# SwiGLU activations worked out, transposed and copied in two halves through two PSUM banks

## What was changed

DVE does each of its three steps twice, for two halves of the columns: half 0 is columns 0 and 1 of every four, half 1 columns 2 and 3 (`pair_cols`), so that each half holds what two of the transposes need. It now waits for `up_done`, `gate_min_ready` and `sig_ready` ahead of the first step. Transposes 0 and 1 go to `M_BANK`, 2 and 3 to `G_BANK`, which is free by then. PE waits for each half of `h` and transposes it; ACT copies each half (128 by 256 elements) in an instruction of its own; the down product of unit 4 is issued in two pieces of four calls (eight matmuls in the trace), each after its copy. The counts in the waits are adapted, and the second pass follows the same banks.

```
+        def pair_cols(t, c):
+            return t.rearrange("p (q k) -> p q k", k=4)[:, :, 2 * c:2 * c + 2]
...
-                    act.wait_ge(h_t_done, i * BODY + (j + 1))
-                    nc.scalar.activation(h_t, M_BANK[:, :].rearrange("p (c n) -> p c n", c=4), ACT.Copy) \
-                      .then_inc(misc_read, 1)
+                    for piece in range(2):
+                        act.wait_ge(h_t_done, i * (2 * BODY) + (2 * j + piece + 1))
+                        nc.scalar.activation(h_t[:, 2 * piece:2 * piece + 2],
+                                             (M_BANK, G_BANK)[piece][:, 0:S].rearrange("p (c n) -> p c n", c=2),
+                                             ACT.Copy).then_inc(misc_read, 1)
...
                     dve.wait_ge(up_done, i * BODY + (j + 1))
-                    chain(nc.vector.tensor_scalar(up_c, U_BANK[:, :], SWIGLU_LIMIT, -SWIGLU_LIMIT,
-                                                  ALU.min, ALU.max), 1)
                     dve.wait_ge(gate_min_ready, i * BODY + (j + 1))
-                    chain(nc.vector.scalar_tensor_tensor(out=up_c, in0=up_c, scalar=1.0, in1=gate_min,
-                                                         op0=ALU.add, op1=ALU.mult), 2)
                     dve.wait_ge(sig_ready, i * BODY + (j + 1))
-                    nc.vector.tensor_tensor(h, up_c, sig, ALU.mult).then_inc(h_ready, 1)
+                    for c in range(2):
+                        up, gm, sg, hc = (pair_cols(a, c) for a in (up_c, gate_min, sig, h))
+                        chain(nc.vector.tensor_scalar(up, pair_cols(U_BANK[:, :], c), SWIGLU_LIMIT, -SWIGLU_LIMIT,
+                                                      ALU.min, ALU.max), 1 + 2 * c)
+                        chain(nc.vector.scalar_tensor_tensor(out=up, in0=up, scalar=1.0, in1=gm,
+                                                             op0=ALU.add, op1=ALU.mult), 2 + 2 * c)
+                        nc.vector.tensor_tensor(hc, up, sg, ALU.mult).then_inc(h_ready, 1)
...
-                    pe.wait_ge(h_ready, i * BODY + (j + 1))
-                    pe.wait_ge(misc_read, i * (3 * BODY) + (3 * j + 3))
-                    transpose_hidden().then_inc(h_t_done, 1)
-
-                    pe.wait_ge(misc_read, i * (3 * BODY) + (3 * j + 4))
-                    for k in range(2):
-                        unit_landed(4 + k)
-                        stream(Y_BANK, hidden_t, tiles(4 + k), 4 * k, k == 0, k == 1) \
-                            .then_inc(pe_unit_used, 1)
+                    pe.wait_ge(misc_read, i * (4 * BODY) + (4 * j + 3))
+                    for c in range(2):
+                        pe.wait_ge(h_ready, i * (2 * BODY) + (2 * j + c + 1))
+                        transpose_hidden(2 * c, 2).then_inc(h_t_done, 1)
+
+                    unit_landed(4)
+                    for c in range(2):
+                        pe.wait_ge(misc_read, i * (4 * BODY) + (4 * j + 4 + c))
+                        last = stream(Y_BANK, hidden_t, tiles(4), 0, c == 0, False, 2 * c, 2)
+                    last.then_inc(pe_unit_used, 1)
+                    unit_landed(5)
+                    stream(Y_BANK, hidden_t, tiles(5), 4, False, True).then_inc(pe_unit_used, 1)
```

More of the change, by code:

```diff
@@ L653, in _ @@
                         act.wait_ge(ovf_pe, e * (6 * CHUNKS) + (6 * n + 5))
-                        nc.scalar.activation(h_t, M_BANK[:, :].rearrange("p (c n) -> p c n", c=4), ACT.Copy) \
-                          .then_inc(ovf_act, 1)
+                        for piece in range(2):
+                            last = nc.scalar.activation(h_t[:, 2 * piece:2 * piece + 2], (M_BANK, G_BANK)[piece][:, 0:S]
+                                                        .rearrange("p (c n) -> p c n", c=2), ACT.Copy)
+                        last.then_inc(ovf_act, 1)
             for t in range(NT):
@@ L887, in _ @@
             base = counts[moe_chain.name]
-            own = 3
+            own = 5
             with dve.Fori(0, TURNS) as i:
@@ L1245, in transpose_scatter, with stream @@
                 return last
-            def stream(dst, lhs, tiles, k0, first, last_one):
-                for k in range(4):
+            def stream(dst, lhs, tiles, k0, first, last_one, start=0, count=4):
+                for k in range(start, start + count):
                     for hf in range(2):
@@ L1252, in stream @@
                                                 tiles[k][:, hf * HALF:(hf + 1) * HALF],
-                                                start=first and k == 0, stop=last_one and k == 3)
+                                                start=first and k == start, stop=last_one and k == 3)
                 return last
@@ L1267, in hidden_t, with transpose_hidden @@
                 return h_t[:, kt % 4, (kt // 4) * CAP:(kt // 4 + 1) * CAP]
-            def transpose_hidden():
-                for k in range(4):
-                    last = nc.tensor.transpose(M_BANK[:, k * P:(k + 1) * P], h[:, feature_cols(k)], ident)
+            def transpose_hidden(start=0, count=4):
+                for k in range(start, start + count):
+                    last = nc.tensor.transpose((M_BANK, G_BANK)[k // 2][:, (k % 2) * P:(k % 2 + 1) * P],
+                                               h[:, feature_cols(k)], ident)
                 return last
@@ L1310, in turn @@
                         if k == 0:
-                            pe.wait_ge(misc_read, i * (3 * BODY) + (3 * j + 1))
+                            pe.wait_ge(misc_read, i * (4 * BODY) + (4 * j + 1))
                         stream(G_BANK, lambda kt: x_sel[:, b, kt, :], tiles(k), 4 * k, k == 0, False) \
@@ L1319, in turn @@
                     pe.wait_ge(scatter_ready, i * BODY + (j + 1))
-                    pe.wait_ge(misc_read, i * (3 * BODY) + (3 * j + 2))
+                    pe.wait_ge(misc_read, i * (4 * BODY) + (4 * j + 2))
                     transpose_scatter().then_inc(scatter_t_done, 1)
```

## The computation

```
def clamped_swiglu_expert(xb, wg, bg, wu, bu, wd, bd):
    g = xb @ wg + bg
    up = xb @ wu + bu
    g = jnp.minimum(g, SWIGLU_LIMIT)
    up = jnp.clip(up, -SWIGLU_LIMIT, SWIGLU_LIMIT)
    h = g * jax.nn.sigmoid(SWIGLU_ALPHA * g) * (up + 1.0)
    return h @ wd + bd
```

## The kernel as it stood

| | us |
|---|---|
| median of 3 runs | 1262.95 (1262.59 to 1267.22) |
| profiled execution, device time | 1264.48 |
| its span, first to last instruction | 1262.7 |
| PE busy | 1158.5 |
| DVE busy | 317.8 |
| ACT busy | 157.0 |
| loads from memory | 460.44 MB, 365 GB/s over the span |

### One profiled run, no edit

The page is one execution under the profiler, slowest core; times in us unless marked ns, Lnnn a source line. Parts: engine busy times, 40 slices in busy tenths (PEclk is TensorE's granted clock), DMA queues, the critical chain, the costliest instruction groups (busy, mean ns, idle before and its releaser), DMA issues.

```text
span 1262.7 us, 15020 instructions
## 1 busy us (share of the span) xinstructions
PE 1158.5 (92%) x6351; PEld 525.3 (42%) x6351; DVE 317.8 (25%) x584; ACT 157.0 (12%) x261; POOL 23.0 (2%) x30
## 2 busy tenths in 40 slices
PE   4899999988999999999999999999999999999995
PEld 4786877643333333333333333333333333333331
DVE  5467543382111111111111111111111111111113
ACT  1101333032001100110110001001100110011100
POOL 0000400010000000000000000000000000000000
PEclk9999999988999999999999999999999999999998
DMA  9958748657899999999999999999999999999950
GB/s 319 381 174 319 265 174 324 246 215 273 345 392 411 409 425 425 420 418 425 426 416 417 423 428 420 419 423 425 413 424 420 420 415 425 421 424 418 424 237 35
DMA packets 58166, 461.91 MB, mean 366 GB/s; under 512 B 6518, under 2 KB 8182, under 8 KB 33434
## 3 DMA queue, kind: packets, MB, share of 16 engines
q1 hardware_dynamic: 53896, 458.32, 88.6%
q10 hardware_dynamic: 4242, 3.19, 0.9%
HBM read 460.44 MB, written 1.05 MB: 365 GB/s over the span
## 4 chain that ended last, share of the span: by engine, by line
PE 86%; DVE 8%; ACT 2%; DMA 2%; issue 1%; SPq 1%; DVEq 0%
PE bank L1251 57%; PE bank L1087 9%; PE bank L1236 5%; PE bank L1277 3%; DMA ring<-w_ada 2%; PE bank L1183 2%; PE bank L1271 2%; DVE acc_region L909 2%; DVE acc_region L906 2%; DVE feat_region L912 2%; PE bank L1169 2%; PE bank L1079 2%; ACT feat_region L637 2%; PE bank L1258 1%; PE bank L1243 1%
## 5 line engine op out<-in xcount | busy, mean ns | idle before, releaser
L1251 PE MATMUL bank<-ring,feat_region 128*64 128x512 f32 x3040 | 721.7, 626 | 23.8 <-ACT feat_region L637 23.0
L1251 PEld LDWEIGHTS bank<-ring,feat_region 128*64 128x64 f32 x3040 | 217.6, 143 | 452.3 <-issue 435.3
L1087 PE MATMUL bank<-feat_region,ring 128*128 128x256 f32 x512 | 114.9, 384 | 1.4 <-ACT feat_region L486 1.4
L1087 PEld LDWEIGHTS bank<-feat_region,ring 128*128 128x128 f32 x512 | 97.9, 192 | 19.3 <-issue 5.9
L914 DVE TENSOR_TENSOR gate_region<-bank,row_region 128x512 f32<-128x512 f32 x32 | 22.1, 692 | 318.7 <-PE bank L1251 318.7
L896 DVE TENSOR_SCALAR gate_region<-bank 128x512 f32<-128x512 f32 x32 | 22.1, 692 | 269.4 <-PE bank L1258 269.4
L906 DVE TENSOR_SCALAR acc_region<-bank 128x512 f32<-128x512 f32 x32 | 22.1, 691 | 221.5 <-PE bank L1258 221.5
L1277 PE MATMUL bank<-gate_region,ln_tok 64*128 64x512 f32 x264 | 74.2, 640 | 0.8 <-DVE gate_region L914 0.8
L629 ACT ACTIVATE feat_region<-bank 128x512 f32<-128x512 f32 x32 | 19.1, 597 | 418.1 <-PE bank L1236 418.1
L1236 PEld LDWEIGHTS bank<-row_region,gate_region 128*128 128x128 bf16 x1584 | 56.3, 118 | 26.3 <-issue 26.0
L1271 PE MATMUL bank<-const,feat_region 128*128 128x128 f32 x128 | 23.9, 309 | 39.8 <-DVE feat_region L912 39.8
(11 more groups left out here) (190 smaller groups left out, 541.5 us busy)
## 6 DMA issues: line engine op xcount, KB each, us to landing
ring<-w_gate SPq DMA_DIRECT2D x64, 2048.0 KB, 9.8
ring<-w_down SPq DMA_DIRECT2D x64, 2048.0 KB, 12.7
ring<-w_up SPq DMA_DIRECT2D x62, 2048.0 KB, 12.1
ring<-w_ada SPq DMA_DIRECT2D x12, 2048.0 KB, 15.8
ring<-w_in SPq DMA_DIRECT2D x9, 2048.0 KB, 11.7
ring<-w_o SPq DMA_DIRECT2D x2, 2048.0 KB, 9.9
ring<-w_pool_out SPq DMA_DIRECT2D x1, 2048.0 KB, 9.9
row_region<-w_up SPq DMA_DIRECT2D x1, 1536.0 KB, 9.7
```

Of the source, the lines that this page charges most:

```text
L1087: last = nc.tensor.matmul(dst[:, q * S:(q + 1) * S], w[:, k, f * P:(f + 1) * P], u_t[:, k, :], start=k == 0, stop=k == KT - 1)
L1251: last = nc.tensor.matmul(dst[hf * CAP:(hf + 1) * CAP, :], lhs(k0 + k), tiles[k][:, hf * HALF:(hf + 1) * HALF], start=first and k == 0, st ...
```

## On the chip

Run time went down by 3.2%.

The changed kernel takes 1223.33 us (median of 4 runs, 1221.3 to 1225.04), the kernel before, run beside it, 1263.19 us. The ratio is 0.9677 with a 95% interval of 0.9651 to 0.9703: 40 us less. The forecast was 1218 us with a range of 1207 to 1247.

A forecast was written before the change was run, and what follows sets the result against it. PE bounds the kernel, the load queue 1.6% behind. Path (16.6 us) and clock (38.6 us) would give PE 1207.5 us, but the queue's last landing at 1199.7 us sets a 1217.5 us span: about 1218 us, range 1207 to 1247.

The forecast's parts named there:

- DVE's halves: Each DVE step on 256 columns, two of every four, was to take 0.425 us, against 0.691 us for 512.
- the upper ends from L845: If stepped reading costs as in reduction L845, a DVE half step takes 0.51 us per place or 0.595 us per element.
- the slower rival: Stepped DVE halves at 0.595 us start the down product 0.50 us later and the clock falls everywhere: 1292 us, chance 0.08.
- The path: From DVE's start to the down product 3.26 us instead of 3.78: 0.52 us an expert, 16.6 us for 32.
- The clock: PE's pauses of 1.36 us instead of 2.01 an expert were to end the falls to 1.2 GHz, returning 38.6 us.
- The price of the falls: Each clock fall makes an expert 1.61 us longer; 24 of 32 experts have one, 38.6 us in all.
- The queue as the next bound: Expert loads need 29.4 us, PE 28.16 us, so the load queue sets the end at about 1218 us; chance 0.58.
- PE's lead: PE runs some 26 us ahead of the loads, loses 1.2 us an expert, and is caught after about 20 experts.
- that rival: The always full queue gives more than 428 GB/s, so PE decides the end: 1208 us, chance 0.05.
- Behind it lies one unit's matmuls: After the last load lands at 1199.7 us, PE has 3.6 us of matmuls left, then 14.2 us to the span's end.
- the scale from the profiled execution to the median: From the span of 1217.5 us to the median time: 1.8 us added, 1.5 us taken off.

The follow-up runs named there:

- the filler: The kernel before with six transposes of the identity into the free gate bank in PE's first pause, path unchanged: 1226.6 us, ratio 0.9695.
- the filler with halved loads: The kernel before with six identity transposes in PE's first pause and loads of 1 MiB instead of 2 from the second turn: 1225.34 us, ratio 0.9692.

## Afterwards

### Why the prediction came out right, and where it was off

**DVE's halves.** Forecast 0.425 us a half step, measured 0.422 to 0.426 us. Reading two columns of every four costs nothing that can be seen, so the upper ends from L845 in the earlier trace rows and with them the slower rival are out. Of the note on lines in the Trainium skill (page "SBUF — State Buffer", section "Door 1: The DMA port swizzle") the first clause fits here, two hits in a line at the full rate: the steps L920 and L922, which read and write SBUF, take 0.426 us. Of a price for each step to a new line, its second clause, nothing shows at pairs.

**The path.** Forecast 3.26 us, measured 3.09 us. I had put 0.03 us between the two halves; in fact the second half's first step starts at 704.37, 0.09 us ahead of the end of the first half's last one (704.03 + 0.43), since it waits for nothing. And from the end of `h` to the transposes it is 0.05 us where I took 0.12 us from the earlier trace rows. So PE's pace is 27.99 us, not 28.16. The time doesn't show this, as the queue sets the end.

**The clock.** This was a judgement, that a third less of pause is enough. It held: no fall in the changed kernel at 1.13 us, none at 1.50 us and none at 1.21 us with the filler; falls at 1.89 and 2.01 us. But these are pauses of one chain; the sum of an expert's idle time is not what decides. In the changed kernel's last experts PE idles ahead of loads too: from 1000 to 1190 us it idles for 190.00 - 176.26 = 13.74 us, 2.1 us in each 29.36 us, and the clock stays at 1.00. There the idle time lies in five places of an expert, none over 0.75 us; in the kernel before it lay in two, with only four transposes between. No run here separates how long a pause is from how near the next one lies. The price of the falls, 24 times 1.61 us, was right too: 38.6 us forecast, 38.1 us measured from the kernel before (1263.48 us, in the runs beside it) to the filler with halved loads (1225.34 us).

**The queue as the next bound.** PE's lead was to last some 20 experts; it ended at 840 us, in the twentieth. Loads land after up to 35.4 us instead of 7.6 to 13.7 us. The parts are: the clock gives 38.1 us, the path 19.7 us, and the queue keeps 17.6 us, which leaves 40.2 us. As differences of neighbouring runs they have to add up to the whole; what speaks for the first is that the filler gives 38.0 us with full loads too (1264.56 - 1226.6). The rate under a full queue is 428 GB/s, 4.89 us a load, as read from the kernel before. The ceiling of 435 GB/s in the Trainium skill's page "DMA: Bandwidth & Descriptors" (section "Specifications") was not reached in 800 us of full queue, so that rival falls.

**The 5 us.** The forecast was 1218 us (1217.8 before it was rounded) and the time 1223.33. The queue as the bound was right; three terms at the end of the sum were off. One is a wrong wait: "Behind it lies one unit's matmuls", said of the last landing. PE doesn't wait for the last landing at all: it waits for the second up unit at 1192.33 and ends the down product 14.2 us later, at 1206.5, where I had put it at 1203.3 us. Of these 3.2 us the last landing itself, 1202.1 instead of 1199.7, makes 2.4 us, most of it because the first load of the loop took 9.7 us to land and not the 7.6 us that I took from the earlier trace rows; 0.8 us come from the wrong wait. The other 2.3 us are the scale from the profiled execution to the median: I took 1.5 us off because the profiled execution of before lay above its median; that of the changed kernel lies 0.8 us below its own.

**What wasn't tried.** A shorter path with the clock falling as before was not built, so the worth of the path is known only with the clock up. Pauses between 1.50 and 1.89 us were not tried either.

### What to carry to other kernels

Where an expert, a layer or a tile has a short chain over three engines during which TensorE idles, look at the granted clock of equal stretches before costing the chain: here the part of the chain that could be cut away was worth 0.7 us an expert, its pauses cost 1.2 us in the mean through the clock, and filling them with useless transposes took off 38 us where the whole change, held back by the queue, took off 40 us. Of a chain cut in pieces, find the cut that carries most (here ACT's copy with the product behind it, 0.53 of 0.69 us, and not the second bank as long as DVE works in halves). And before summing gains on one engine, work out the next bound from the queue's own rows: a load queue at a share of 1.00 with 1.6% in hand gives back only that much and the lead in the buffers, and the wait that then counts is the last one in the chain, not the last landing.

### What the runs showed of the hardware beyond the prediction

- Transposes of the identity as a filler kept the granted clock at 1.00 over 918 us, as useful matmuls do.
- Falls appeared at pauses that are short: 1.25 and 0.76 us with 0.75 us of transposes between them. 2.1 us an expert, in five places of at most 0.75 us, brought none (1000 to 1190 us of the changed kernel).
- A VectorE step that waits for nothing starts 0.09 us ahead of the recorded end of the one in front of it; a chained one follows it after 0.03 us.
- In a full queue a load cut in two costs 0.09 us an expert (29.45 against 29.36 us in the mean of ten).
